# Moving two multiplications of the recurrences stage from VectorE to GpSimd

## The chip, the cores and the metric

The kernel runs on one core of a Trainium2 chip. The metric is device time in microseconds of that core. Three runs of the kernel before gave 4548.6, 4561.4 and 4563.12 us; the median is 4561.4 us. Engines are called by the profile's names: PE is TensorE, ACT is ScalarE, DVE is VectorE, POOL is GpSimd, SP is SyncE.

## The reference, cut to what matters

The program is two layers of an attention, convolution and Fourier block, and then one block of three recurrences. The change touches only one stage of the last block, in which two of the recurrences run side by side over 2048 tokens. One is the gated recurrence `hgrn2_chunked` (4 heads of 128), the other the state space recurrence `ssd_chunked` (16 heads of 64, in 2 groups, state of 128, chunks of 128 tokens). The latter and its norm are:

```
def step(state, inp):                      # one chunk of 128 tokens
    xi, ai, bi, ci = inp
    cum = cumsum(ai); L = exp(cum_t - cum_s) where causal
    y = einsum(cb, L, xi)                              # inside the chunk
    y = y + einsum(ci, state) * exp(cum)               # from the state
    last = cum[:, -1]
    state = state * exp(last) + einsum(bi, exp(last - cum), xi)
    return state, y
...
yc = (yc + ssd_d * xs) * silu(ssd_z)
yc = rmsnorm(yc in 2 groups of 512, ssd_norm_w)
```

The two operations of interest are `state * exp(last)`, here called the decay, and the last multiplication of the rmsnorm, with the inverse root of the mean square, here called the norm. (The weight of the norm is applied in a later stage.)

## The kernel before, in words

All is fp32. The program is a row of stages; the one that matters is `mixers` (names that begin with `mix_` in the trace). It treats the 16 chunks `c` of 128 tokens of the gated recurrence and 32 units `u` of the state space recurrence (a unit is one chunk of one group: `c = u // 2`, `g = u % 2`). Time is cut into ticks `T`. Every engine has a loop over the same ticks, written out by hand, and executes its list strictly in that order; semaphores (`wait_ge`, `then_inc`) join the lists. A tick does four of the eight levels of the gated recurrence, called by position `ahead(0)` to `ahead(3)` on ACT and POOL and `hg(0)` to `hg(3)` on DVE, and one unit `u = T - 2` of the other; `back` is the unit before. Even ticks also close a chunk of the gated recurrence (PE's `output`, DVE's `hgates` and `hupdate`). The ticks alternate, even and odd, and so do units.

A level goes round the engines: DVE makes two differences of cumulated decays (`difference`, two instructions of 256 elements per partition, into `mix_X`), ACT takes their exponential, POOL multiplies with the queries (`product`), PE forms scores one chunk later (`level`), DVE picks them through a mask (`pick`, COPY_PREDICATED into `mix_S`).

A unit `u` goes: PE turns the inputs (`turn`, needs the state's addition `stated` of the unit before, since both use the PSUM bank `psX`); ACT moves them and takes the exponentials; POOL multiplies with the scores (`widen`, two halves, into `mix_L`); DVE scales the inputs (`xtimes`); PE reads the state (`between`, semaphore `intered`) and forms the update (`update`, `updated`); DVE scales what came from the state (`scale`), decays the state and adds the update (`advance`). One tick later DVE joins the parts (`join`, semaphore `mixed`), POOL multiplies with the gate (`gate`), ACT squares; one more tick later PE sums, ACT forms the inverse root (`root`, semaphore `rooted`), the norm is multiplied in (`normed`) and POOL issues the store (`store`).

POOL's list in one tick is: `store`, `hstore` (of odd ticks' chunks), `ahead(0)`, `widen(u, 0)`, `ahead(1)`, `gate(back)`, `widen(u, 1)`, `ahead(2)`, `ahead(3)`. DVE's is: `hg(0)`, in even ticks `hgates` and `hupdate`, `xtimes`, `hg(1)`, `join(back)`, `hg(2)`, `scale`, `advance`, `hg(3)`, `norm` (of unit `T - 4`), in odd ticks `hscale`. Levels `ahead` and the differences end two chunks' worth of ticks before the end: they are there for units 0 to 27, and not for the last four.

Of the kernel before, what the change touches and what calls it, by code (L numbers as in the profile page):

```python
# [2040 lines left out]
def mixers(nc, name, q_d, k_d, cum_d, kc_d, v_d, hgate_d, mask_d, hout_d,  # L2041
# [19 lines left out]
    HP = SW // SH  # L2061
# [3 lines left out]
    with Stage(nc, name) as s:  # L2065
# [46 lines left out]
        def unit(T):  # L2112
            return T - LAG if 0 <= T - LAG < U else None
# [9 lines left out]
        def at(c):  # L2123
            return slice(c * P, (c + 1) * P)

        @block.sync
        def _(sp):
            def hload(c):
                d = c % 3
                wait(sp, levelled, (c - 2) * NM)  # L2130
                wait(sp, houted, c - 2)
                for dst, src in ((hc, cum_d), (hkc, kc_d), (hq, q_d), (hk, k_d)):
                    sp.dma_start(dst[:, d], src[:, :, at(c)].rearrange("h p t -> p h t")).then_inc(h_in[d], 16)

            def vload(c):
                wait(sp, hupdated, c - 1)
                wait(sp, houted, c - 1)
                sp.dma_start(v[:, c % 2], v_d[c]).then_inc(v_in[c % 2], 16)
                wait(sp, hgated, c - 1)
                sp.dma_start(hgate[:, c % 2], hgate_d[:, :, at(c)].rearrange("h p t -> p h t")).then_inc(hg_in[c % 2], 16)  # L2140

            def uload(u):
                c, g, r = u // 2, u % 2, u % 4
                wait(sp, gated, u - 3)
                wait(sp, updated, u - 3)
                sp.dma_start(xs[:, r], x_d[g * GT:(g + 1) * GT, :, at(c)].rearrange("a p t -> p a t")).then_inc(u_in[r], 16)
                sp.dma_start(Bt[:, r], x_d[SG * GT + g, :, at(c)]).then_inc(u_in[r], 16)
                sp.dma_start(Ct[:, r], x_d[SG * GT + SG + g, :, at(c)]).then_inc(u_in[r], 16)
                sp.dma_start(zb[:, r], z_d[g * GT:(g + 1) * GT, :, at(c)].rearrange("a p t -> p a t")).then_inc(u_in[r], 16)

            def rowstore(r):
                cc = slice(r * CH, (r + 1) * CH)
                sp.wait_ge(row_set, r + 1)
                sp.wait_ge(row_nc, r + 1)
                sp.dma_start(rows_d[0, :, cc], A[0:SH, cc].bitcast(F32)).then_inc(row_out[r], 16)
                sp.dma_start(rows_d[1, :, cc], A[32:32 + SH, cc].bitcast(F32)).then_inc(row_out[r], 16)
                sp.dma_start(rows_d[2, :, cc], nrow[:, r % 2]).then_inc(row_out[r], 16)

            def bload(c):
                sp.wait_ge(row_out[c // 4], 48)  # L2160
                wait(sp, spread, 4 * (c - 1))
                wait(sp, filled, 2)
                sp.dma_start(Bm[64:66, c % 2].bitcast(F32).rearrange("r q (h t) -> r (q h) t", t=P), rows_d[0:2, :, at(c)]).then_inc(b_in[c % 2], 16)

            def eload(u):
                c, g, r = u // 2, u % 2, u % 4
                sp.wait_ge(row_out[c // 4], 48)
                wait(sp, scaled, u - 3)
                for w in range(2):
                    src = rows_d[2, g * SHG:(g + 1) * SHG, at(c)].rearrange("(a w) t -> w a t", w=2)[w]  # L2170
                    sp.dma_start(E[w * HP:(w + 1) * HP, r], src.unsqueeze(0).broadcast_to([HP, GT, P])).then_inc(e_in[r], 16)

            hload(0)
            sp.dma_start(dtT, dt_d[0:SH]).then_inc(dt_in, 16)
            for dst, src in ((bias, bias_d), (alog, alog_d), (skip, skip_d), (tri, tri_d), (neg, neg_d)):
                sp.dma_start(dst[:], src).then_inc(const_in, 16)
            sp.dma_start(mask[:], mask_d).then_inc(mask_in, 16)
            sp.dma_start(L[0:ROWS].rearrange("p a h t -> p (a h t)"), sel_d[:, 0:4 * CH]).then_inc(sel_in, 16)
            sp.dma_start(xdt[0:ROWS, 0].rearrange("p h e -> p (h e)"), sel_d[:, 4 * CH:5 * CH]).then_inc(sel_in, 16)
            hload(1)  # L2180
            vload(0)
            uload(0)
            for r in range(2):
                rowstore(r)
            bload(0)
            eload(0)
            hload(2)
            uload(1)
            eload(1)
            for r in range(2, 4):  # L2190
                rowstore(r)
            for T in range(1, TICKS):
                c = T // 2
                if T % 2 == 1:
                    if c + 1 < C:
                        bload(c + 1)
                        vload(c + 1)
                u = unit(T)
                if u is not None and u + 2 < U:
                    uload(u + 2)  # L2200
                    eload(u + 2)
                if T % 2 == 0 and c + 2 < C:
                    hload(c + 2)

        @block.gpsimd
        def _(pool):
# [32 lines left out]
            def gate(u):  # L2239
                pool.wait_ge(mixed, u + 1)  # L2240
                tt(o[:, u % 4], o[:, u % 4], zb[:, u % 4], ALU.mult).then_inc(gated, 1)

            def store(u):
                c, g = u // 2, u % 2
                pool.wait_ge(normed, u + 1)
                pool.dma_start(sout_d[g * GT:(g + 1) * GT, :, at(c)].rearrange("a p t -> p a t"), o[:, u % 4]).then_inc(s_out[u % 4], 16)
# [7 lines left out]
            for T in range(TICKS + 1):  # L2254
                u, lv = unit(T), levels(T)
                back = unit(T - 1)
                ahead = lambda i: product(lv[i][0] + 1, lv[i][1]) if lv[i] and lv[i][0] + 1 < C else None
                if unit(T - 3) is not None:
                    store(unit(T - 3))
                if late(T - 1) is not None:  # L2260
                    hstore(late(T - 1))
                ahead(0)
                if u is not None:
                    widen(u, 0)
                ahead(1)
                if back is not None:
                    gate(back)
                if u is not None:
                    widen(u, 1)
                ahead(2)  # L2270
                ahead(3)
            for r in range(4):
                pool.wait_ge(s_out[r], 16 * (U // 4))
            for r in range(2):
# [147 lines left out]
        def _(dve):  # L2422
# [46 lines left out]
                dve.wait_ge(hrooted, c + 1)  # L2469
                tt(ho[:, c % 2], ho[:, c % 2], bcast(hrs[:], H), mul).then_inc(hscaled, 1)  # L2470

            def heads(t, u):
                return t[:, u // 2, u % 2 * SHG:(u % 2 + 1) * SHG]

            def xtimes(u):
                dve.wait_ge(turned, u + 1)
                x = psX[:].rearrange("p (h e) -> p h e", h=SHG)
# [18 lines left out]
                wait(dve, mixed, u)  # L2496
                tt(t1[:], psY[:].rearrange("p (a t) -> p a t", a=GT), E[:, u % 4], mul).then_inc(scaled, 1)

            def norm(u):
                dve.wait_ge(rooted, u + 1)  # L2500
                tt(o[:, u % 4], o[:, u % 4], bcast(rs[:], GT), mul).then_inc(normed, 1)

            def advance(u):
                g = u % 2
                dve.wait_ge(intered, u + 1)
                wait(dve, stated, u - 1)
                tt(state[:, g], state[:, g], bcast(heads(dec, u), HP, 2), mul).then_inc(decayed, 1)
                dve.wait_ge(decayed, u + 1)
                dve.wait_ge(updated, u + 1)
                tt(state[:, g], state[:, g], psX[:].rearrange("p (h e) -> p h e", h=SHG), add).then_inc(stated, 1)  # L2510
# [35 lines left out]
            for T in range(TICKS + 1):  # L2546
                u, lv = unit(T), levels(T)
                back = unit(T - 1)

                def hg(i):  # L2550
                    if lv[i]:
                        c, n = lv[i]
                        pick(c, n)
                        if c + 1 < C:
                            difference(c + 1, n)

                hg(0)
                if T < 2:
                    row_full(2 * T)
                if T == 0:  # L2560
                    dve.wait_ge(small, 5)
                    tt(wdt[:], wdt[:], dt[:], mul).then_inc(dts, 1)
                    dve.wait_ge(dts, 6)
                    dve.wait_ge(small, 6)
                if tail(T) is not None:
                    hgates(tail(T))
                    hupdate(tail(T))
                if u is not None:
                    xtimes(u)
                hg(1)  # L2570
                if T < 2:
                    row_full(2 * T + 1)
                if back is not None:
                    join(back)
                hg(2)
                if u is not None:
                    scale(u)
                    advance(u)
                hg(3)
                if unit(T - 2) is not None:  # L2580
                    norm(unit(T - 2))
                if late(T) is not None:
                    hscale(late(T))

# [443 lines left out]
```

## Time and profile before

| | |
|---|---|
| median of three runs | 4561.4 us (4548.6 to 4563.12) |
| the profiled execution: span from first to last instruction | 4559.3 us |
| granted TensorE clock, mean | 0.936 |
| PE busy, share of the span | 3952.4 us, 87% |
| DVE busy | 2492.7 us, 55% |
| ACT busy | 1577.1 us, 35% |
| POOL busy | 1068.6 us, 23% |

The profile gives no other time of its execution than the span; the span is 2.1 us under the median of the runs. The shares are means over stages with different limits. The stage `mixers` takes some 490 of the 4559 us (its first unit's state is read at 3713 us and its last store is issued at 4155.70 us). How a row of the trace reads: in a timeline, the start in us from the span's beginning, the duration in us, the engine, the line of the kernel, the operation, output <- inputs with shapes, how many were merged, and in brackets the idle time before it and what ended that. In the group view, the count, the busy time in us and the mean of one in ns, then the idle time of the engine just before.

### The profile page before, as it was taken

To read this page: it belongs to the slowest core of one execution; us is meant where nothing else is said; L and a number is where in the kernel's file an instruction comes from. 1 tells how busy PE (TensorE), PEld (TensorE's weight loads), DVE (VectorE), ACT (ScalarE), POOL (GpSimd) and SP (SyncE) were. 2 spreads that over 40 slices of the span, in tenths; PEclk is the share of its full clock that TensorE was granted. 3 is DMA by queue.
4 is the path that set the end of the run, shared out by engine and by line. 5 is a ranking of instruction groups with operands and counts; after the bars stand their busy time and mean duration, and the time that the engine had idled before them with its cause. 6 is when DMAs were issued, how large, how long until landed. Compare 5 with 4: busy or idle time off the path is not lost. (4 is left out here: it accounts for less than half of the span.)

```text
span 4559.3 us, 51754 instructions
## 1 busy us (share of the span) xinstructions
PE 3952.4 (87%) x19424; PEld 3242.9 (71%) x19424; DVE 2492.7 (55%) x3378; ACT 1577.1 (35%) x2589; POOL 1068.6 (23%) x876
## 2 busy tenths in 40 slices
PE   4659998798796999879879799999997968887998
PEld 1548886687475888668748588878886657775886
DVE  2635943687374594368736653330000479995564
ACT  2332102676221210267622222241111755554331
POOL 0431110121121111012111111111110046664454
PEclk8879998899897999989989899999999989998999
DMA  5342222422474212242246412231111365654453
GB/s 216 118 146 72 76 79 72 109 62 55 159 245 141 74 74 79 79 105 59 65 154 224 176 69 75 77 143 69 69 74 69 129 152 146 150 139 162 179 192 113
DMA packets 315762, 529.50 MB, mean 116 GB/s; under 512 B 26790, under 2 KB 203686, under 8 KB 299592
## 3 DMA queue, kind: packets, MB, share of 16 engines
q1 hardware_dynamic: 277002, 353.97, 25.3%
q0 software_dynamic: 38544, 172.69, 10.2%
q8 instruction: 131, 2.15, 0.2%
q14 instruction: 85, 0.70, 0.1%
HBM read 373.57 MB, written 153.00 MB: 115 GB/s over the span
## 5 line engine op out<-in xcount | busy, mean ns | idle before, releaser
L455 PE MATMUL in_ps<-h,in_wp 128*128 128x512 f32 x6624 | 1508.4, 390 | 9.9 <-POOL in_wp L620 9.9
L455 PEld LDWEIGHTS in_ps<-h,in_wp 128*128 128x128 f32 x6624 | 1247.1, 188 | 271.0 <-POOL in_wp L620 11.6
L1719 PE MATMUL out_ps<-out_y,out_wp 128*128 128x512 f32 x2976 | 690.1, 394 | 32.7 <-ACT out_y L1574 25.2
L1719 PEld LDWEIGHTS out_ps<-out_y,out_wp 128*128 128x128 f32 x2976 | 562.7, 189 | 159.9 <-issue 33.2
L590 DVE SCALAR_TENSOR_TENSOR cy<-cu,in_cw,cy 128x2048 f32<-128x2048 f32 x120 | 314.5, 2621 | 4.3
L903 PE MATMUL att_O<-att_pT,att_vs 128*128 128x512 f32 x960 | 301.3, 422 | 0.0
L518 ACT ACTIVATE in_ob<-in_ps 128x2048 f32<-128x2048 f32 x37 | 69.7, 1884 | 664.1 <-PE in_ps L455 664.1
L1636 POOL TENSOR_TENSOR out_wp<-out_w,out_wp 128x2048 fp32r<-128x2048 f32 (+1 forms) x48 | 192.6, 4014 | 411.7 <-ACT out_wp L1567 411.6
L620 POOL TENSOR_TENSOR in_wp<-in_w,in_wp 128x1024 fp32r<-128x1024 f32 x75 | 201.7, 2691 | 286.0 <-ACT in_wp L468 250.3
L1027 DVE TENSOR_TENSOR att_pT<-att_T,att_pT 128x512 fp32r<-128x512 f32 x320 | 219.4, 686 | 72.6 <-ACT att_pT L956 64.4
L1982 DVE TENSOR_SCALAR hi_z<-hi_z 128x4 f32<-128x4 f32 x1 | 0.2, 172 | 462.7 <-ACT hi_z L1939 462.7
L1006 DVE CUSTOM_DVE_ANT_0 att_S<-att_S,att_mk,att_nsink 128x640 f32<-128x640 f32 x256 | 227.0, 887 | 6.1 <-PE att_S L883 5.7
L945 ACT ACTIVATE att_prob<-att_S,att_nm 128x640 f32<-128x640 f32 x256 | 203.5, 795 | 49.5 <-DVE att_nm L1006 44.5
L956 ACT ACTIVATE att_pT<-att_T 128x512 fp32r<-128x512 f32 x320 | 190.1, 594 | 87.6 <-PE att_T L891 87.3
L468 ACT ACTIVATE in_wp<-in_w 128x1024 fp32r<-128x1024 f32 x75 | 79.3, 1057 | 372.1 <-ACTq L486 226.1
L441 PE MATMUL in_ps<-h,in_wp 128*128 128x512 f32 x576 | 143.9, 414 | 64.9 <-ACT h L475 64.9
L891 PE MATMUL att_T<-att_ident,att_prob 128*128 128x128 f32 x1280 | 193.3, 274 | 0.0
L441 PEld LDWEIGHTS in_ps<-h,in_wp 128*128 128x128 f32 x576 | 113.4, 198 | 95.5 <-ACT in_wp L468 66.2
L837 POOL TENSOR_TENSOR att_qs<-att_qf,att_qs 64x512 fp32r<-64x512 f32 x64 | 82.1, 1284 | 383.8 <-ACT att_qs L938 383.8
L634 POOL DMA_DIRECT2D gates<-in_ob x36 | 20.6, 571 | 630.1 <-ACTq L521 630.1
L903 PEld LDWEIGHTS att_O<-att_pT,att_vs 128*128 128x128 f32 x960 | 156.8, 190 | 14.7 <-DVE att_pT L1027 0.9
L891 PEld LDWEIGHTS att_T<-att_ident,att_prob 128*128 128x128 f32 x1280 | 152.2, 141 | 10.9 <-DVE att_pT L1027 0.6
(484 smaller groups left out, 6230.1 us busy)
## 6 DMA issues: line engine op xcount, KB each, us to landing
in_w<-in_w_in SPq DMA_DIRECT2D x75, 512.0 KB, 3.4
gates<-in_ob POOLq DMA_DIRECT2D x36, 1024.0 KB, 4.2
out_w<-in_w_out SPq DMA_DIRECT2D x32, 1024.0 KB, 4.8
out_mw<-in_w_ada_rows SPq DMA_DIRECT2D x48, 512.0 KB, 3.8
att_qf<-q SPq DMA_DIRECT2D x64, 256.0 KB, 4.4
out_yr<-y SPq DMA_DIRECT2D x16, 1024.0 KB, 6.9
x<-out_x POOLq DMA_DIRECT2D x64, 256.0 KB, 3.9
out_yr<-y SPq DMA_DIRECT2D x32, 512.0 KB, 5.6
```

Of the source, the lines that this page charges most:

```text
L441: mm = nc.tensor.matmul(ps[:, q, cc], wp[:, q, i, k], h[:, j, k, cc], start=(n + k == 0), stop=(n == 2 and k == KT - 1))
L455: mm = nc.tensor.matmul(ps[:, q, c * W:(c + 1) * W], wp[:, q, i, k], h[:, j, k, c * W:(c + 1) * W], start=(n + k == 0), stop=(n == 2 and k ...
L590: stt(y[:, t], u[:, t, k:k + N], cw31[:, t, k:k + 1], y[:, t], ALU.mult, ALU.add).then_inc(tapped, 1)
L620: pool.tensor_tensor(wp[:, q, 1], wt[:, q], wp[:, q, 0].bitcast(F32), ALU.subtract).then_inc(parted, 1)
L891: tr = nc.tensor.transpose(psT[:, n % 2, j * P:(j + 1) * P], prob[:, b % 2, 2 * j + g, kt * P:(kt + 1) * P], ident[:])
L903: mm = nc.tensor.matmul(psO[:, b % 2], vs[:, at, part, g * HD:g * HD + P], pT[:, r, side], start=(u + n == 0), stop=(u == U - 1 and n == 2))
L945: nc.scalar.activation(prob[:, b % 2, hh], psS[:, n % 2, S0:S0 + NK], ACT.Exp, bias=nm[:, b % 2, hh:hh + 1], scale=-1.0, accum_out=den[:, ...
L956: nc.scalar.activation(pT[:, m % 4, 0], psT[:, n % 2], ACT.Copy).then_inc(led, 1)
L1006: nc.vector.tensor_tensor_reduce(out=S, in0=S, in1=m, scale=1.0, scalar=nsink[:, 1, hh:hh + 1], op0=ALU.add, op1=ALU.min, accum_out=nm[:, ...
L1027: tt(pT[:, m % 4, 1], psT[:, n % 2], pT[:, m % 4, 0].bitcast(F32), ALU.subtract).then_inc(freed, 1)
L1636: pool.tensor_tensor(wp[:, u % NW, 1], wt[:, u % 2], wp[:, u % NW, 0].bitcast(F32), ALU.subtract).then_inc(parted, 1)
L1719: mm = nc.tensor.matmul(ps[:, u % NB, :W], wp[:, u % NW, a, k], y[:, c % 2, b, k], start=(i + k == 0), stop=(i == 2 and k == KY - 1))
```

## The change

The state's decay and the norm's multiplication leave DVE's list and enter POOL's. In POOL's tick the decay stands between `ahead(2)` and `ahead(3)`, and the norm after `ahead(3)`, as the tick's last. The semaphores are the same ones: DVE's addition still waits for `decayed`, POOL's store for `normed`. Nothing is computed otherwise. `heads` is now defined for both engines. In the first tick of units POOL also waits for the constants (`set_up`, `small`).

```
+            def decay(u):                                   # POOL
+                pool.wait_ge(intered, u + 1)
+                wait(pool, stated, u - 1)
+                tt(state[:, u % 2], state[:, u % 2], bcast(heads(dec, u), HP, 2), ALU.mult).then_inc(decayed, 1)
+
+            def norm(u):                                    # POOL
+                pool.wait_ge(rooted, u + 1)
+                tt(o[:, u % 4], o[:, u % 4], bcast(rs[:], GT), ALU.mult).then_inc(normed, 1)
...
                 ahead(2)
+                if u is not None:
+                    if u == 0:
+                        pool.wait_ge(set_up, 6)
+                        pool.wait_ge(small, 6)
+                    decay(u)
                 ahead(3)
+                if unit(T - 2) is not None:
+                    norm(unit(T - 2))
...
-            def norm(u):                                    # DVE
-                dve.wait_ge(rooted, u + 1)
-                tt(o[:, u % 4], o[:, u % 4], bcast(rs[:], GT), mul).then_inc(normed, 1)
...
             def advance(u):                                 # DVE
                 g = u % 2
-                dve.wait_ge(intered, u + 1)
-                wait(dve, stated, u - 1)
-                tt(state[:, g], state[:, g], bcast(heads(dec, u), HP, 2), mul).then_inc(decayed, 1)
                 dve.wait_ge(decayed, u + 1)
                 dve.wait_ge(updated, u + 1)
                 tt(state[:, g], state[:, g], psX[:].rearrange("p (h e) -> p h e", h=SHG), add).then_inc(stated, 1)
...
                 hg(3)
-                if unit(T - 2) is not None:
-                    norm(unit(T - 2))
                 if late(T) is not None:
                     hscale(late(T))
```

POOL's list before, from the gate of an odd tick to the first halves of the next tick (`mix_X` are levels, `mix_L` is `widen`, `mix_o<-mix_o,mix_z` the gate; names behind "waits" that begin with other stages' names are semaphores used again):

```order
L2241 TENSOR_TENSOR mix_o<-mix_o,mix_z 128x512 [waits mix_mixed]
L2237 TENSOR_TENSOR mix_L<-mix_L,mix_CB 128x512 [waits mix_expd,mix_moved]
L2231 TENSOR_TENSOR mix_X<-mix_X,mix_q 128x256 [waits attc0_signed]
L2220 TENSOR_TENSOR mix_X<-mix_X,mix_q 128x512 [waits attc0_signed]
L2246 DMA y<-mix_o 128x4x128 [waits mix_normed]
L2250 DMA y<-mix_ho 128x4x128 [waits outc0_gathered]
L2231 TENSOR_TENSOR mix_X<-mix_X,mix_q 128x4x64 [waits attc0_signed]
L2237 TENSOR_TENSOR mix_L<-mix_L,mix_CB 128x512 [waits mix_expd,mix_moved]
```

And the same place of POOL's list now:

```order
L2244 TENSOR_TENSOR mix_o<-mix_o,mix_z 128x512 [waits mix_mixed]
L2240 TENSOR_TENSOR mix_L<-mix_L,mix_CB 128x512 [waits mix_expd,mix_moved]
L2234 TENSOR_TENSOR mix_X<-mix_X,mix_q 128x256 [waits attc0_signed]
L2249 TENSOR_TENSOR mix_state<-mix_state,mix_dec 128x512 [waits mix_stated,mix_intered]
L2223 TENSOR_TENSOR mix_X<-mix_X,mix_q 128x512 [waits attc0_signed]
L2253 TENSOR_TENSOR mix_o<-mix_o,mix_rs 128x512 [waits mix_rooted]
L2258 DMA y<-mix_o 128x4x128 [waits mix_normed]
L2262 DMA y<-mix_ho 128x4x128 [waits outc0_gathered]
L2234 TENSOR_TENSOR mix_X<-mix_X,mix_q 128x4x64 [waits attc0_signed]
L2240 TENSOR_TENSOR mix_L<-mix_L,mix_CB 128x512 [waits mix_expd,mix_moved]
```

The decay has come behind the gate, the second `widen` and `ahead(2)` of its tick, and the norm stands ahead of the store and of the whole next tick.

DVE's list before, from the join of an even tick to the first pick of the next (`mix_S` is the pick, `mix_X` the differences, `mix_t` the `scale`):

```order
L2491 TENSOR_TENSOR mix_o<-mix_o,mix_t 128x512 [waits mix_joined]
L2452 COPY_PREDICATED mix_S<-mix_mask,mix_psL 128x512 [waits outc0_stored14,outc0_yparted,outc0_stored13]
L2445 TENSOR_TENSOR mix_X<-mix_cum 128x16x16
L2446 TENSOR_TENSOR mix_X<-mix_cum,mix_kc 128x16x16
L2497 TENSOR_TENSOR mix_t<-mix_psY,mix_E 128x512 [waits mix_mixed,mix_etimed,mix_intered]
L2507 TENSOR_TENSOR mix_state<-mix_state,mix_dec 128x512 [waits mix_stated,mix_intered]
L2510 TENSOR_TENSOR mix_state<-mix_state,mix_psX 128x512 [waits mix_updated,mix_decayed]
```

The same place of DVE's list now:

```order
L2507 TENSOR_TENSOR mix_o<-mix_o,mix_t 128x512 [waits mix_joined]
L2471 COPY_PREDICATED mix_S<-mix_mask,mix_psL 128x512 [waits outc0_stored14,outc0_yparted,outc0_stored13]
L2464 TENSOR_TENSOR mix_X<-mix_cum 128x16x16
L2465 TENSOR_TENSOR mix_X<-mix_cum,mix_kc 128x16x16
L2513 TENSOR_TENSOR mix_t<-mix_psY,mix_E 128x512 [waits mix_mixed,mix_etimed,mix_intered]
L2519 TENSOR_TENSOR mix_state<-mix_state,mix_psX 128x512 [waits mix_updated,mix_decayed]
```

The addition L2519 now follows the scaling directly, and what it waits for under `mix_decayed` comes from POOL.

## Rows read from the trace of the kernel before

**Rows 1.** The page's first line.

```profile
span 4559.3 us, 51754 instructions
```

**Rows 2.** Windows, eight steady ticks: busy us of each engine, clock, DMA share, GB/s.

```profile
3834.20:3942.60 108.40, 91.70 (x726) 81.05 (x725) 106.41 (x170) 60.67 (x157) 70.97 (x66) 0.97 0.57 149
```

**Rows 3.** Groups of DVE instructions, 3668 to 4160 us: decay, then norm.

```profile
L2507 DVE TENSOR_TENSOR mix_state<-mix_state,mix_dec 128x512 f32<-128x512 f32 x32 | 35.0, 1094 | 0.0
L2501 DVE TENSOR_TENSOR mix_o<-mix_o,mix_rs 128x512 f32<-128x512 f32 x32 | 33.8, 1056 | 4.5 <-ACT mix_rs L2346 4.5
```

**Rows 4.** Group of POOL instructions, the same stretch: scores (`widen`).

```profile
L2237 POOL TENSOR_TENSOR mix_L<-mix_L,mix_CB 128x512 f32<-128x512 f32 x64 | 88.7, 1386 | 5.7 <-ACT mix_Btok L2326 5.7
```

**Rows 5.** Timeline of all engines, 3889.3 to 3897.2 us: start, duration, engine.

```profile
3890.21 1.45 POOL L2241 TENSOR_TENSOR mix_o<-mix_o,mix_z 128x512 f32<-128x512 f32 x1
...
3890.46 1.49 DVE L2446 TENSOR_TENSOR mix_X<-mix_cum,mix_kc 128x256 f32<-128x256 f32 x1
...
3895.56 0.68 DVE L2501 TENSOR_TENSOR mix_o<-mix_o,mix_rs 128x512 f32<-128x512 f32 x1
```

**Rows 6.** Timeline of DVE, an odd tick, from the addition before it.

```profile
3893.66 0.69 DVE L2510 TENSOR_TENSOR mix_state<-mix_state,mix_psX 128x512 f32<-128x512 f32 x1
...
3904.71 0.68 DVE L2497 TENSOR_TENSOR mix_t<-mix_psY,mix_E 128x512 f32<-128x512 f32 x1
3905.31 1.16 DVE L2507 TENSOR_TENSOR mix_state<-mix_state,mix_dec 128x512 f32<-128x512 f32 x1
3906.50 0.69 DVE L2510 TENSOR_TENSOR mix_state<-mix_state,mix_psX 128x512 f32<-128x512 f32 x1
```

**Rows 7.** Timeline of POOL, the same odd tick.

```profile
3896.38 0.73 POOL L2231 TENSOR_TENSOR mix_X<-mix_X,mix_q 128x256 f32<-128x256 f32 x1 [2.16 <-ACT mix_X L2284]
3897.05 0.79 POOL L2246 DMA_DIRECT2D y<-mix_o  x1
...
3899.17 1.27 POOL L2237 TENSOR_TENSOR mix_L<-mix_L,mix_CB 128x512 f32<-128x512 f32 x1
3901.80 1.29 POOL L2231 TENSOR_TENSOR mix_X<-mix_X,mix_q 128x256 f32<-128x256 f32 x1 [1.36 <-ACT mix_X L2284]
3903.06 1.45 POOL L2241 TENSOR_TENSOR mix_o<-mix_o,mix_z 128x512 f32<-128x512 f32 x1
3904.47 1.45 POOL L2237 TENSOR_TENSOR mix_L<-mix_L,mix_CB 128x512 f32<-128x512 f32 x1
3905.88 1.29 POOL L2231 TENSOR_TENSOR mix_X<-mix_X,mix_q 128x256 f32<-128x256 f32 x1
```

**Rows 8.** Timeline of all engines, end of the even tick behind it.

```profile
3918.10 1.53 POOL L2241 TENSOR_TENSOR mix_o<-mix_o,mix_z 128x512 f32<-128x512 f32 x1
...
3919.59 1.45 POOL L2237 TENSOR_TENSOR mix_L<-mix_L,mix_CB 128x512 f32<-128x512 f32 x1
...
3921.01 1.17 POOL L2231 TENSOR_TENSOR mix_X<-mix_X,mix_q 128x256 f32<-128x256 f32 x1
...
3921.63 0.69 DVE L2510 TENSOR_TENSOR mix_state<-mix_state,mix_psX 128x512 f32<-128x512 f32 x1
```

**Rows 9.** Timeline of all engines: PE at the start of that even tick.

```profile
3907.89 0.49 PE L2617 MATMUL mix_psO<-mix_S,mix_v 128*128 128x128 f32 x2 [2.37 <-DVE mix_S L2452]
```

**Rows 10.** Timeline of DVE: the state's addition of units 2, 11 and 27.

```profile
3748.40 0.69 DVE L2510 TENSOR_TENSOR mix_state<-mix_state,mix_psX 128x512 f32<-128x512 f32 x1
...
3877.64 0.69 DVE L2510 TENSOR_TENSOR mix_state<-mix_state,mix_psX 128x512 f32<-128x512 f32 x1
...
4105.30 0.69 DVE L2510 TENSOR_TENSOR mix_state<-mix_state,mix_psX 128x512 f32<-128x512 f32 x1
```

**Rows 11.** Timeline of all engines, 4134 to 4165 us: the last units.

```profile
4137.70 1.75 POOL L2237 TENSOR_TENSOR mix_L<-mix_L,mix_CB 128x512 f32<-128x512 f32 x1
...
4138.35 0.69 DVE L2510 TENSOR_TENSOR mix_state<-mix_state,mix_psX 128x512 f32<-128x512 f32 x1
...
4154.71 0.69 DVE L2501 TENSOR_TENSOR mix_o<-mix_o,mix_rs 128x512 f32<-128x512 f32 x1 [1.84 <-ACT mix_rs L2346]
```

More of the change, by code:

```diff
@@ L2124, in at, with heads @@
             return slice(c * P, (c + 1) * P)
+        def heads(t, u):
+            return t[:, u // 2, u % 2 * SHG:(u % 2 + 1) * SHG]
         @block.sync
@@ L2470, in hscale @@
                 tt(ho[:, c % 2], ho[:, c % 2], bcast(hrs[:], H), mul).then_inc(hscaled, 1)
-            def heads(t, u):
-                return t[:, u // 2, u % 2 * SHG:(u % 2 + 1) * SHG]
             def xtimes(u):
```

## Prediction

> **What bounds the kernel now.** I read the page first. Its span is 4559.3 us [rows 1], and the shares of busy time say nothing of this change, since it touches one stage of some 490 us. So the next view was a table of windows in that stage: over eight steady ticks of 108.4 us DVE is busy 106.4, PE 91.7, POOL 71.0 and ACT 60.7 [rows 2]. DVE looks like the bound, and two of its instructions in every tick are to go. The groups give their price: the decay 1094 ns and the norm 1056 ns in the mean, 32 of each [rows 3]. Taken alone that is 68.8 us less for the engine that looks full.
>
> Then I read the timelines of DVE and POOL side by side, since a full engine may be full of waiting. Two things stand there. First, the two engines shut each other out. A difference of 256 elements took 1.49 us; it began 0.25 us after a POOL multiplication of 1.45 us and ended 0.29 us after that one's end. The norm took 0.68 us with POOL idle [rows 5], so its mean of 1056 ns, like the decay's 1094, is in good part waiting for POOL. The Trainium skill, page "SBUF — State Buffer", section "SBUF: two separate sides", states this as an exclusive lock between GpSimd and a VectorE instruction with two SBUF inputs, held for the whole instruction; the trace agrees in these durations.
>
> Second, the period is regular. The addition to the state comes 12.84 us after the one before in an odd tick (3893.66 to 3906.50) and 15.13 or 16.02 us after it in an even one [rows 6, 8, 10]. Over units 2 to 27 there are 25 steps in 356.9 us, 13 odd ones of 12.84, which leaves 15.83 for the mean even one [rows 10]. Even ones are longer because PE first closes a chunk. It starts that when the last pick behind the addition is done, after 2.37 us of idleness [rows 9], then turns the next inputs, and only then can ACT, POOL and DVE go on. So the addition stands on a loop through the engines: addition, PE's turn, ACT's exponentials, POOL's `widen`, DVE's join, POOL's gate, DVE's scaling and decay, addition.
>
> **The change part by part.** What it removes from DVE: the decay, 1.16 us in a steady tick [rows 6], and the norm, 0.68 us free or up to the mean above. What it adds to POOL: two multiplications of 512 elements. Rows of that form on POOL last 1.27 us when undisturbed [rows 7] and 1386 ns in the mean [rows 4]; back to back they cost about 0.03 less, so I take 1.25. The decay reads its factors with a stride of zero in the innermost dimension, which no POOL row shows. The nearest rows are 1.27 free and, as the longest, 1.75 with DVE between [rows 11]. Below nothing it can't be, as it must read and write 512 elements. I take 1.25 and keep 0.5 us more as the upper end.
>
> Where POOL does it decides. The decay is behind the gate, the second `widen` and `ahead(2)` in POOL's list, and these three run there without a gap already. DVE's addition must wait for all four.
>
> Even tick: POOL's `ahead(2)` starts at 3921.01 with no idle time before it [rows 8]. It lasts 1.17 there because DVE's decay has the lock; without that, 0.7 as its like at 0.73 [rows 7]. So the decay runs on POOL from 3921.7 to 3922.95, and the addition starts at 3923.0 instead of 3921.63 [rows 8]: 1.4 us later. Nothing before that in the tick comes sooner, because its start is tied to PE's closing of the chunk, which hangs on the addition before and not on the norm. So 1.4 us on the loop.
>
> Odd tick: the same reckoning with POOL's `ahead(2)` at 3905.88 [rows 7] gives 3906.6 for the decay's start, 3907.85 for its end and 3907.9 for the addition instead of 3906.50 [rows 6]: also 1.4. But here the norm stands in front. POOL's `ahead(3)` runs from 3896.38, and the store follows at 3897.05 [rows 7]. Now 1.25 us of norm comes between, so the store, `ahead(0)` (0.7) and the first `widen` follow on each other, and the `widen` starts at 3899.8 instead of 3899.17 [rows 7]. Behind it POOL had been idle 1.36 us before `ahead(1)` [rows 7], for an exponential whose differences DVE could only make after that `widen`. DVE is up to 0.6 us earlier now, having no norm to do. If the differences slip in while POOL issues its store, `ahead(1)` follows at once at 3901.05, 0.75 earlier, and the addition is only 0.65 later than before. If they are caught behind the `widen` as now, the 0.6 adds to the 1.4 and makes 2.0. I take 1.0, somewhat nearer the lower end, since POOL's idle time is there to be used.
>
> Hidden: the norm in even ticks lies in POOL's idle time while PE closes the chunk, and stores get later by up to 1.25 us, which nobody waits for. If that cover is gone it shows as a later `ahead(0)`.
>
> Sum over the stage: `ahead` runs for units 0 to 27, that is 14 even and 14 odd ticks: 14 x 1.4 + 14 x 1.0 = 33.6. The last four units have no `ahead`. For unit 30 the addition started at 4138.35, and the second `widen` ran from 4137.70, 1.75 long with DVE's decay inside [rows 11]; without it 1.27, then 1.25 of decay: 4140.2, so 1.9 later. The other three I estimate together at 0.6, so 2.5. The very last norm takes 1.27 instead of 0.69 [rows 11]: 0.6. Clock: PE's idle time of 2.37 ahead of the chunk's closing [rows 9] grows by about the addition's delay, and an even step costs 15.13 or 16.02 [rows 6, 8, 10]. Were all at 16.02 or above, some 14 x 0.4 = 6 would come on top of the present mean of 15.83. I take half, 3. Together 33.6 + 2.5 + 0.6 + 3 = 39.7 us on the span of 4559.3: 4599.0. The span stands 2.1 under the median of the runs of 4561.4, so about 4601.
>
> A page speaks against the change too: the Trainium skill, "Perfetto Trace Analysis", section "Optimizing Scalar/DVE Operations", warns that VectorE and GpSimd share an SBUF read port, so moving operations between them might not help. That is the second rival below.
>
> **The rivals.** *DVE is the bound after all (faster).* What speaks for it is 106.4 of 108.4 us busy [rows 2]. Then each tick of the 28 loses what DVE no longer does, 1.16 + 1.06, or 62 us in all: about 4500. It needs POOL to have the decay done when DVE asks, that is by 3905.4 in the odd tick, after the scaling that starts at 3904.71 [rows 6]; POOL is then still in the second `widen`, to 3905.92 [rows 7]. Unless POOL's list moves up by over 2 us, this can't be. It decides from the point where DVE's waiting at the addition is shorter than the 1.16 saved.
>
> *The lock is the bound (slower).* A moved operation holds the lock for 1.27 instead of 0.68 us [rows 5, 7]: 28 x 2 x 0.59 = 33 us, 4594. DVE's differences and joins would be stretched then, and DVE not idle ahead of its addition. For it: the lock decides many durations now. Against it: POOL is busy only 71 of 108 us [rows 2].
>
> *Nothing moves.* DVE's two freed microseconds per tick let differences and picks run earlier by as much as the addition is late; POOL's whole list then shifts forward by 1 to 1.4 us. For it: POOL's idle gaps before `ahead(1)` and `ahead(3)`, 1.36 and 2.16 [rows 7]. Against it: those gaps hang on DVE's work behind the addition. 4561.
>
> *Dear decay or clock.* The zero stride costs 0.5 more in 32 decays (16 us) or the clock falls in every even tick: 4610 to 4620.
>
> **How the numbers follow.** Forecast 0.68, lock 0.08, dear 0.10, nothing 0.08, faster 0.06. The forecast's odd tick alone spans 14 x 0.65 to 14 x 2.0, or 4596 to 4615; with some compensation as in the third rival half of the loss is left, 4580. Range 4580 to 4620, which leaves the faster case and most of the unchanged one out. What can be told from no change is 0.3%, 13.7 us. Slower by more: 0.68 + 0.08 + 0.10 and a small part of the rest, 0.87. Within: 0.07. Faster: 0.06.
>
> **What would show it.** In the profile after, DVE should idle about 2.4 us between scaling and addition in even ticks, released by POOL's decay, where it idled 0.0; its busy time per tick should fall to about 11 us while the tick gets longer. POOL should run gate, `widen`, `ahead(2)` and decay without gaps. Steps between additions should be near 16.5 or 17.4 (even) and 13.5 to 14.8 (odd). POOL's decay and norm should last 1.27 free. I am wrong if the additions are less than 27 us apart over two ticks, if DVE's addition starts at once behind its scaling, or if POOL's decay takes 2 us.

## The result, and the profile after

The changed kernel takes 4622.85 us (median of four runs, 4617.33 to 4625.14) against 4562.02 for the kernel before, of which a fourth run was taken beside it: ratio 1.0134, 95% interval 1.0118 to 1.0150. It is slower, as forecast, but by 60.8 us where 39.7 were forecast, and so just beyond the range's end of 4620.

The profiled execution's span is 4619.6 us, 60.3 above the one before [rows 1]. To compare the stage I take eight ticks of each kernel, from the state's addition of unit 7 to that of unit 15. This sets one reading right: the window of 108.4 us in [rows 2] was called eight ticks there and in the prediction, but it begins and ends at no addition and is about seven and a half. Eight ticks of the kernel before are 115.0 us, and 131.2 in the changed one. First the kernel before, then the changed one, columns as in [rows 2]:

```profile
3819.48:3934.47 114.99, 98.29 (x760) 87.06 (x760) 112.54 (x177) 64.05 (x165) 75.19 (x69) 0.96 0.59 148
```
```profile
3832.40:3963.60 131.20, 103.95 (x760) 92.51 (x760) 107.19 (x160) 63.56 (x165) 91.29 (x85) 0.91 0.53 130
```

DVE is busy for 13.4 us of a tick instead of 14.1. The two instructions that left it had taken 2.2, so most of that came back in the ones that stayed. It now idles 3.0 us per tick, where it idled 0.3.

The group view of DVE between 3668 and 4220 us says what it idles for. The addition to the state waits 69.7 us in all for POOL's decay, 2.2 us each time; before, DVE decayed the state itself without waiting [rows 3]. The other line is the second of the two differences, which is stretched more than before by waiting inside its own duration: 703 ns in the mean before, 1116 now (the first of the two, L2464, is stretched less than before: 516 ns instead of 679). The first line is of the kernel before.

```profile
L2446 DVE TENSOR_TENSOR mix_X<-mix_cum,mix_kc 128x256 f32<-128x256 f32 x80 | 56.3, 703 | 0.0
```
```profile
L2465 DVE TENSOR_TENSOR mix_X<-mix_cum,mix_kc 128x256 f32<-128x256 f32 x80 | 89.3, 1116 | 0.0
...
L2519 DVE TENSOR_TENSOR mix_state<-mix_state,mix_psX 128x512 f32<-128x512 f32 x32 | 22.0, 687 | 69.7 <-POOL mix_state L2249 69.7
```

The same view of POOL gives the price of the two moved multiplications, beside the form that I took it from [rows 4]: the decay 1037 ns, cheaper than the 1.25 taken, and the norm 1340.

```profile
L2253 POOL TENSOR_TENSOR mix_o<-mix_o,mix_rs 128x512 f32<-128x512 f32 x32 | 42.9, 1340 | 1.5 <-ACT mix_rs L2365 1.5
L2249 POOL TENSOR_TENSOR mix_state<-mix_state,mix_dec 128x512 f32<-128x512 f32 x32 | 33.2, 1037 | 0.3 <-PE mix_psY L2667 0.3
```

POOL's timeline of one odd tick answers to [rows 7]:

```profile
3951.24 0.80 POOL L2234 TENSOR_TENSOR mix_X<-mix_X,mix_q 128x256 f32<-128x256 f32 x1 [2.75 <-ACT mix_X L2303]
3952.00 1.45 POOL L2253 TENSOR_TENSOR mix_o<-mix_o,mix_rs 128x512 f32<-128x512 f32 x1
3953.75 0.79 POOL L2258 DMA_DIRECT2D y<-mix_o  x1 [0.29 <-POOL mix_o L2253]
3954.56 0.87 POOL L2234 TENSOR_TENSOR mix_X<-mix_X,mix_q 128x256 f32<-128x256 f32 x1
3955.41 1.25 POOL L2240 TENSOR_TENSOR mix_L<-mix_L,mix_CB 128x512 f32<-128x512 f32 x1
3957.68 1.30 POOL L2234 TENSOR_TENSOR mix_X<-mix_X,mix_q 128x256 f32<-128x256 f32 x1 [1.03 <-ACT mix_X L2303]
...
3961.76 0.84 POOL L2234 TENSOR_TENSOR mix_X<-mix_X,mix_q 128x256 f32<-128x256 f32 x1
```

The norm lasts 1.45 us, stretched by a difference of DVE. The store then waits 0.29 us for the norm's own end, because both are on one engine and the store reads what the norm wrote. The first `widen` starts 6.20 us behind the addition's start of 3948.52 plus 0.69; before, it was 4.82 behind [rows 6, 7]. DVE's timeline of the same tick shows the rest:

```profile
3948.52 0.69 DVE L2519 TENSOR_TENSOR mix_state<-mix_state,mix_psX 128x512 f32<-128x512 f32 x1 [2.25 <-POOL mix_state L2249]
...
3954.06 0.80 DVE L2464 TENSOR_TENSOR mix_X<-mix_cum 128x256 f32<-128x256 f32 x1
3954.78 2.17 DVE L2465 TENSOR_TENSOR mix_X<-mix_cum,mix_kc 128x256 f32<-128x256 f32 x1
3956.87 0.68 DVE L2505 TENSOR_TENSOR mix_o<-mix_psY,mix_xD 128x512 f32<-128x512 f32 x1
```

The first of the two differences did start while POOL issued the store, but took 0.80 us instead of the 0.41 that it takes alone. So the second began 0.22 us into `ahead(0)`, and took 2.17. It did not get in between POOL's `ahead(0)` and `widen`, which follow each other without a gap; it ended 0.29 us behind the `widen`'s end at 3956.66. So it was caught behind two POOL instructions, and the join behind it (L2505 here) is 1 us late: 8.35 us behind the addition before it, where it was 7.32. Of the 13 odd ticks of units 3 to 27 twelve have this difference of 2.17 or 2.18. In the other, of unit 23, the second instruction of the join was caught instead, for 3.18, and the step is 15.73.

PE's timeline at the start of the next even tick answers to [rows 9], and below it stands the window of the output that begins there:

```profile
3931.66 0.80 PE L2624 MATMUL mix_psO<-mix_S,mix_v 128*128 128x128 f32 x2 [3.64 <-DVE mix_S L2471]
```
```profile
3931.60:3936.90 5.30, 5.24 (x24) 5.24 (x25) 3.62 (x6) 0.10 (x1) 2.63 (x3) 0.50 0.53 137
```

PE idled 3.64 us ahead of it, not 2.37, and the granted clock was 0.50, its lower level of 1.2 GHz, over all of it. That is the worst case and not the rule. Taken from the first to the last multiplication of PE's closing of a chunk, in the twelve even ticks of units 4 to 26, the clock is 0.50 in two, 0.62 to 0.66 in nine, so lowered for a part of it, and 1.00 in one. In the kernel before it is 0.62 to 0.68 in seven and 1.00, the upper level of 2.4 GHz, in five. One output of each kind, both of the kernel before:

```profile
3907.90:3910.70 2.80, 2.80 (x25) 2.80 (x26) 2.80 (x4) 1.29 (x5) 1.96 (x3) 1.00 0.67 48
3879.00:3883.30 4.30, 4.28 (x24) 4.28 (x25) 4.03 (x6) 1.32 (x5) 2.42 (x3) 0.63 0.42 106
```

All that follows is measured by the steps between additions of units 2 to 27, 13 odd and 12 even ones, from DVE's timelines of each profile. In the changed kernel the odd step is 15.17 us in the mean (12.84 before) and the even one 17.55 (15.83 before).

### The profile page after: what moved, and what is told of

Read it like the earlier page. It is cut to its first block and busy times, and to the rows that moved or that the text cites. A ratio compares the mean times of both kernels' runs of the same rounds, so it can differ in the third digit from the quotient of the medians.

```text
span 4619.6 us, 51755 instructions
## 1 busy us (share of the span) xinstructions
PE 3980.2 (86%) x19424; PEld 3269.8 (71%) x19424; DVE 2462.4 (53%) x3314; ACT 1574.6 (34%) x2589; POOL 1132.3 (25%) x940
## 5 line engine op out<-in xcount | busy, mean ns | idle before, releaser
L518 ACT ACTIVATE in_ob<-in_ps 128x2048 f32<-128x2048 f32 x37 | 69.7, 1884 | 664.1 <-PE in_ps L455 664.1
```

## The experiments

Theory A: the addition waits for POOL's list, and this delay stands on the loop. Theory B: the lock between the two engines is what costs. The table gives every kernel that was run. Each ratio is to runs of the kernel before that were taken beside it, whose medians lie between 4560.4 and 4563.4.

| kernel | median us | ratio to before (95% interval) | odd step | even step |
|---|---|---|---|---|
| kernel before | 4562.02 | | 12.84 | 15.83 |
| changed kernel | 4622.85 | 1.0134 (1.0118 to 1.0150) | 15.17 | 17.55 |
| decay only, late | 4602.88 | 1.0085 (1.0069 to 1.0102) | 14.11 | 17.48 |
| norm only | 4583.38 | 1.0046 (1.0030 to 1.0063) | 13.92 | 16.26 |
| decay early | 4539.22 | 0.9945 (0.9929 to 0.9962) | 12.60 | 14.35 |
| both early | 4549.43 | 0.9970 (0.9959 to 0.9981) | 13.44 | 14.35 |
| changed, PE filled | 4608.70 | 1.0104 (1.0087 to 1.0121) | 15.19 | 16.12 |
| before and a spare product | 4569.52 | 1.0017 (1.0007 to 1.0027) | 13.29 | 15.61 |
| before, PE filled | 4557.22 | 0.9993 (0.9983 to 1.0002) | 12.86 | 15.14 |
| norm only, stores late | 4563.35 | 1.0009 (0.9999 to 1.0018) | 12.81 | 15.96 |
| decay early, norm last, stores late | 4543.95 | 0.9960 (0.9947 to 0.9974) | 12.57 | 14.35 |
| changed, stores late | 4638.06 | 1.0155 (1.0139 to 1.0171) | 14.14 | 19.68 |

**Decay only, at its late place.** The edit, against the changed kernel:

```
-                if unit(T - 2) is not None:      # POOL
-                    norm(unit(T - 2))
+                if unit(T - 2) is not None:      # DVE, behind hg(3)
+                    norm(unit(T - 2))
```

> Of the changed kernel's two moves only the state's decay is on GpSimd (at its late place, behind ahead(2)); the norm is back on VectorE. Theory A (the addition to the state waits for GpSimd's list, and that delay stands on the loop): each addition comes 1.26 us later, the steps between additions are about 14.1 in odd ticks (12.84 before) and about 17.5 in even ones (15.83 before, clock included), together 14 x 1.26 + 14 x 1.7 = 41 us and 2 to 3 in the last units: about 4606. Theory B (the lock between GpSimd and VectorE is what costs, by the time that a multiplication holds it): half of the 61 us lost, about 4592, with VectorE not idle ahead of its addition but its instructions longer.

The steps came to 14.11 and 17.48, the time to 4602.88. DVE's addition idles 70.6 us for POOL's decay in this profile:

```profile
L2521 DVE TENSOR_TENSOR mix_state<-mix_state,mix_psX 128x512 f32<-128x512 f32 x32 | 22.0, 688 | 70.6 <-POOL mix_state L2249 70.6
```

Theory A's numbers hold. So the late decay costs 1.27 us in an odd tick.

**Norm only.** Against the changed kernel, `decay(u)` leaves POOL and DVE's `advance` has it again.

> Only the norm is on GpSimd, as the tick's last; the decay is back on VectorE. Theory A: in odd ticks the norm, with 0.3 us of waiting for its own end ahead of the store, pushes GpSimd's next tick, and joins and gates come 1.0 us later; even steps stay as before. Odd steps 13.9, even steps 15.8, 14 x 1.0 + 0.6 = 15 us: about 4577. Theory B: about half of the 61 us, 4592. Theory C (VectorE is the bound once the decay does not wait): VectorE saves 1.06 us per unit and the time falls to about 4533.

The odd step of 13.92 is A's, 1.08 us longer. The even one rose too, by 0.43, since more outputs fell into the lower clock (ten of twelve, where it was seven); the time is 6 us over the expected one. Theory C, that DVE gets faster by what it no longer does, is refuted.

**Decay early.** The decay stands on POOL, but ahead of the second `widen`; the norm is on DVE.

```
                     gate(back)
                 if u is not None:
+                    decay(u)
                     widen(u, 1)
                 ahead(2)
-                if u is not None:
-                    decay(u)
```

> The decay is on GpSimd, but directly behind gate(back) and ahead of the second widen; the norm is on VectorE. Theory A (the place in the list is what cost, not the engine): the decay is done when VectorE has scaled, and the addition comes 0.6 to 0.9 us sooner than before in every tick: 28 x 0.65 = 18 us less than before, about 4544. Theory B (the lock): the work on GpSimd is the same as in the decay-only kernel, so the time is too, about 4592 or whatever that one gives, and no less than before.

It is the fastest kernel of the study, 24 us under the runs of the kernel before beside it (4563.4) and 64 under the decay-only one, with the same instructions on the same engines. Only the place differs. Theory B alone can't give that. DVE's timeline: the addition waits 0.33 us, not 2.2.

```profile
3892.64 0.68 DVE L2510 TENSOR_TENSOR mix_t<-mix_psY,mix_E 128x512 f32<-128x512 f32 x1
3893.65 0.69 DVE L2520 TENSOR_TENSOR mix_state<-mix_state,mix_psX 128x512 f32<-128x512 f32 x1 [0.33 <-POOL mix_state L2249]
```

PE's idleness ahead of the output fell to 1.59 us, and every even step is 14.35: none of the longer ones is left. So a part of the gain is the clock: an even step is 15.14 in the kernel before when PE is kept busy (below), which leaves 0.69 us of the fall from 15.83 to the clock and 0.79 to the addition that comes sooner.

**Both early.** The decay as above, the norm on POOL between `ahead(2)` and `ahead(3)`.

> Both operations on GpSimd: the decay behind gate(back), the norm between ahead(2) and ahead(3), where GpSimd was idle for 2.2 us in every other tick. Theory A: the norm costs GpSimd nothing there in even ticks (it may push ahead(3) by 0.5), so about as the kernel with the early decay, 4540 to 4550. Theory B: both hold the lock as in the changed kernel, about 4620.

Even steps are 14.35 as without the norm, odd ones 0.84 longer: in them the first `widen` starts 6.21 us behind the addition's end, 0.85 later than without the norm. So the norm still costs something in the odd tick, though far less than B says. It helps in no tick.

**The changed kernel with PE kept busy.** Twelve multiplications of no use stand ahead of PE's output, into the bank that it then overwrites.

```
             def output(c):
                 q = c % 2
+                wait(pe, hstated, c)
+                wait(pe, hsquared, c)
+                for i in range(12):
+                    mm(psO[:, (i & 3) * P:((i & 3) + 1) * P], ident[:], ident[:], start=True, stop=True)
                 pe.wait_ge(picked, (c + 1) * NM)
```

> The changed kernel with 12 more multiplications of 128 columns on TensorE, of no use, into the bank that the chunk's output overwrites, at the place where TensorE idles 3.6 us ahead of it. Theory A1 (part of the even steps is TensorE's lower clock after that longer idleness): the output runs at the upper clock, even steps fall from 17.55 to 16.1 to 16.4 us, odd ones stay at 15.1; 14 x 1.15 to 1.4 = 16 to 20 us less than the changed kernel: about 4605. Rival (the clock is not in the loop, or the idleness not its cause): even steps stay at 17.5 and the time at 4623.

All twelve even steps are 16.11 to 16.13, and the output's window has the upper clock:

```profile
3931.40:3934.20 2.80, 2.78 (x24) 2.78 (x25) 2.80 (x4) 0.07 (x1) 2.50 (x3) 1.00 0.60 78
```

So 1.43 us of the changed kernel's even step is the lower clock. The time fell by 14 us, less than 14 x 1.43 = 20. In the profile the 31 steps from the first addition to the last take 18.4 us less, but the first addition comes at 3728.3 us, 7.9 later than the changed kernel's, and why is not settled.

**The kernel before with a spare product.** POOL multiplies 128x512 elements more, at the decay's late place and behind the same wait, into a tile that nobody reads.

```
                 ahead(2)
+                if u is not None:
+                    pool.wait_ge(intered, u + 1)
+                    wait(pool, spared, u)
+                    tt(spare[:], xs[:, u % 4], ones_b, ALU.mult).then_inc(spared, 1)
                 ahead(3)
```

> The kernel before, with VectorE's list as it was, and one more multiplication of 128x512 on GpSimd into a spare tile that nobody reads, behind the same wait at the late place of the decay. Theory A (waiting for GpSimd's result costs, its load and lock do not): nobody waits for it, odd steps rise by at most 0.5, even ones not: 4563 to 4570. Theory B (the lock): GpSimd holds it 1.25 us longer in every unit while VectorE still does all its own, so the loss is at least that of the late decay alone (4603, 40 us), or 28 x 1.25 = 35 us: 4598 or more.

It took 9 us more than the runs of the kernel before beside it (4560.46), where the decay-only kernel took 39 more. The product is even longer than the decay on POOL:

```profile
L2279 POOL TENSOR_TENSOR mix_spare<-mix_x,mix_ones 128x512 f32<-128x512 f32 x32 | 42.7, 1334 | 0.3 <-PE mix_psY L2669 0.3
```

The load and the lock at this place cost 0.45 us per odd tick, in which the first `widen` starts 0.45 later, and nothing in an even one (15.13 to 15.15 and 16.0 to 16.6 as before); waiting for the result costs the rest.

**The kernel before with PE kept busy.** The same edit with eight multiplications.

> The kernel before with 8 such multiplications of no use at the same place, where TensorE idles 2.37 us. Theory A1: the seven of twelve even steps that were 16.0 to 16.6 become 15.13, mean 15.83 to 15.13, 14 x 0.7 = 10 us: about 4553. Rival: even steps stay a mix, 4563.

The steps came as said, all even ones 15.12 to 15.15. The time fell by 3 us only (interval 0.9983 to 1.0002), not by 10, which can't be told from none. In its profile the steps from the first addition to the last take 7.5 us less, and what stands ahead of and behind them 2.8 more. The steps show the clock's part in the stage; that it buys 10 us in the whole is not shown.

**Norm only, stores late.** The stores are issued behind the next tick's first `widen`.

```
-                if unit(T - 3) is not None:
-                    store(unit(T - 3))
-                if late(T - 1) is not None:
-                    hstore(late(T - 1))
                 ahead(0)
                 if u is not None:
                     widen(u, 0)
+                if unit(T - 3) is not None:
+                    store(unit(T - 3))
+                if late(T - 1) is not None:
+                    hstore(late(T - 1))
```

> The norm alone on GpSimd as in the norm-only kernel (4583), but the stores are issued behind the next tick's first widen instead of ahead of its ahead(0). Theory A2 (the odd tick's loss of 1.08 us comes from the first widen starting 1.4 us late: norm 1.45, 0.3 of waiting for its end, and the store of 0.8 in front of it): without waiting and store in front, widen starts about where it did before, and odd steps fall from 13.92 to 12.9 or 13.1: 14 x 0.9 = 13 us less, about 4570. Rival (the norm's own time on GpSimd or its lock makes the odd step long): odd steps stay at 13.9, 4583.

The odd step is 12.81, and the first `widen` starts 4.90 us behind the addition's end, where it was 4.82 before and 6.21 in the norm-only kernel. The norm is as long as there and in the same place; only the stores went. So the whole 1.08 us was the delay of `ahead(0)` and `widen` by the norm, the wait for its end and the store together, and neither the norm's own time nor its lock costs anything in the odd tick by itself. The price shows in even ticks: three of the five whose clock was lowered are 17.4 to 17.5 long, where the kernel before has 16.0 to 16.6.

**Decay early, norm last, stores late.**

> Both operations on GpSimd, the decay early (behind gate(back)), the norm last in the tick, the stores behind the next tick's first widen. By theory A the decay gives what the early decay alone gave (steps 12.6 and 14.35, 4539) and the norm costs nothing in this arrangement: odd steps 12.4 to 12.8, even 14.35, about 4539, within 5 either way. By the lock theory the norm adds its 1.25 us of lock to every unit: 4555 or more.

Odd steps are 12.57 and even ones 14.35, the time 4543.95, as A says. It is no better than the early decay alone: here a norm less on DVE gains nothing.

**The changed kernel, stores late.**

> The changed kernel (late decay, norm last in the tick) with only the stores moved behind the next tick's first widen. Theory A2: the norm's 1.08 us of the odd step vanish and the late decay's 1.27 stay: odd steps 15.17 to 14.1, even steps as in the changed kernel, 14 x 1.07 = 15 us less than it: about 4608. Rival: odd steps stay at 15.1, 4623.

This missed. The odd step fell to 14.14, as A2 says, but eleven of twelve even steps rose to 20.0, and the kernel is 15 us slower than the changed one. In these eleven PE's closing of the chunk ran wholly at the lower clock (0.50). The twelfth, at 1.00, is 16.12 like those of the changed kernel with PE filled. POOL and DVE in one of the eleven, and then the same difference in the twelfth:

```profile
3948.05 0.80 POOL L2258 DMA_DIRECT2D y<-mix_o  x1
3948.84 0.75 POOL L2262 DMA_DIRECT2D y<-mix_ho  x1
3949.61 0.79 POOL L2234 TENSOR_TENSOR mix_X<-mix_X,mix_q 128x256 f32<-128x256 f32 x1
3950.37 1.26 POOL L2244 TENSOR_TENSOR mix_o<-mix_o,mix_z 128x512 f32<-128x512 f32 x1
3951.60 1.26 POOL L2240 TENSOR_TENSOR mix_L<-mix_L,mix_CB 128x512 f32<-128x512 f32 x1
3953.88 0.73 POOL L2234 TENSOR_TENSOR mix_X<-mix_X,mix_q 128x256 f32<-128x256 f32 x1 [1.02 <-ACT mix_X L2303]
```
```profile
3949.75 3.39 DVE L2465 TENSOR_TENSOR mix_X<-mix_cum,mix_kc 128x256 f32<-128x256 f32 x1
```
```profile
3780.53 1.50 DVE L2465 TENSOR_TENSOR mix_X<-mix_cum,mix_kc 128x256 f32<-128x256 f32 x1
```

In even ticks the two stores had lain in POOL's idle time. Now they push `ahead(1)` so that it, the gate and `widen` follow without a gap, and a DVE difference waited through all three, ending 0.28 us behind the last one. It does so in all eleven long steps. But that row of POOL is not enough: in the twelfth step it is as tight, and there the difference began 0.29 us into the gate and waited for the gate alone. In the long ones it began 0.14 us into `ahead(1)`, with the lower clock ahead of it. So the 3.9 us between 16.12 and 20.0 are put together: 2.2 is what a wholly lowered clock costs in the changed kernel too (18.26 and 18.31 there), and the other 1.7 comes with the caught difference. Whether the stores also made the clock fall is not shown.

## Why the prediction was half right

The mechanism was right. The addition waits for POOL's gate, `widen`, `ahead(2)` and decay, and the idle time of about 2.4 us that was foretold is there (2.25 us in the even tick shown, 2.36 in the odd one behind it, 2.2 in the mean). The even tick's 1.4 us without the clock was 0.98 (16.12 with PE filled, against 15.14): the decay takes 1.04 instead of 1.25, and `ahead(2)` starts 14.36 us behind the addition before instead of 14.51.

The step that failed is the odd tick's, "I take 1.0". Its measured size is 15.17 - 12.84 = 2.33, above even the upper end of 2.0 that I gave. The two single moves give it in parts: 1.27 for the late decay (14.11) and 1.08 for the norm (13.92), together 2.35. So the first part was near the 1.4 that I had. For the norm I chose that DVE's differences slip in while POOL issues its store, and subtracted. They don't: the norm was stretched to 1.45, the store waited 0.29 for it, and one difference was caught behind two POOL instructions. The term that I had for this case was 0.6, the delay of the first `widen`, and left out that waiting and that stretch: the `widen` came 1.38 late.

The second term that was too small is the clock: I took 3 us. The even step of the changed kernel is 17.55 with and 16.12 without the lower clock, that of the kernel before 15.83 and 15.14. The difference is 1.43 - 0.69 = 0.74, times the 13 even steps up to unit 27 gives 9.6 us. My cap of 6 called 16.02 the price of an even step in the lower clock, and reckoned wrongly with it: 16.02 is 0.19 over the mean of 15.83 and not 0.4. And 16.02 is the cheapest of the seven steps whose clock was lowered; they go up to 16.61, and their mean is 1.19 over 15.14. In the changed kernel eleven are lowered instead of seven, and each costs 1.56 in the mean: 2.2 in the two at 0.50, 1.4 in the others.

One sign that I named failed too: DVE's busy time was to fall to about 11 us per tick and is 13.4. I took two instructions off and left the others as long as they were, but the differences wait longer for POOL now.

The sum by the measured sizes: 14 x 2.33 = 32.6 for the odd steps and 13 x 1.72 = 22.4 for the even ones up to unit 27 (12.7 of the latter is the wait, 9.6 the clock). Unit 0 has no step before it and starts when it did. The last units give 4.6, as their additions take 45.6 us from unit 27 to 31 instead of 41.0, and what stands behind the last addition 1.0. That is 60.6, against 60.3 in the span.

The rivals: DVE as the bound fell with the norm-only kernel, which became slower. "Nothing moves" fell with the result. The lock as the bound fell with the early decay and the spare product; but the lock is in the result, as the differences caught behind several POOL instructions. Of the last rival the dear decay fell: it is cheaper than the form I took. Its other half, the clock in every even tick, nearly came true with eleven of twelve.

## What to carry to other kernels

An engine that is 98% busy may still not be the bound: look for the wait that closes the loop, not for the fullest list. A step that a loop waits for goes to another engine's list only at a place where that engine has nothing of lower urgency ahead of it; here the same decay was worth 5.5 per thousand faster in one place of the same list and 8.5 slower in another. When an instruction moves to the engine of its consumer, count the wait for its own end as well.

## What was not expected of the hardware

- A DVE instruction with two inputs in SBUF that meets a row of POOL multiplications without gaps may wait for several, not for one: 2.17 us behind two and 3.39 behind three, where alone it takes 0.41. In other places it got in between two of them, as in 3905.31 of [rows 6]. The changed kernel with late stores has both: three times the wait in the eleven ticks with the lower clock, the wait for one in the twelfth, with the same row on POOL. What decides this is open.
- The 128x512 multiplication on POOL whose second input has a stride of zero in the innermost dimension took 1.04 us, others of that size 1.25 to 1.27 undisturbed.
- TensorE's granted clock in the output was lowered more often where the engine had idled longer just before. After 1.59 us (decay early) it is 1.00 in all twelve outputs; after 2.37 us (kernel before) 1.00 in five; after 3.62 us (changed kernel) 1.00 in one, whose step of 16.14 is as short as with PE filled. Filling the idleness brought 1.00 in all twelve of both kernels. But this idleness alone doesn't decide: the same 2.37 us goes with 1.00 and with 0.63, and 2.81 to 2.83 us in the changed kernel with late stores with 0.50 eleven times and 1.00 once. What decides between them is open, and it moves the mean even step by a few tenths between kernels that idle alike (15.83 before, 15.61 with the spare product).
